# A two-block network on one core: half-height score and row products, a down projection with its wait per tile, and another order of groups within odd experts

### What does this kernel compute?

```python
# first block: mixers, then 32 experts, 4 per token, D = FF = 1024, 256 tokens
hcat = xf[tok] @ w1[e] + b1[e]
act = h_glu * sigmoid(1.702 * h_glu) * (h_lin + 1)
y = act @ w2[e] + b2[e]
# second block, layer 0: 16 query heads of 64 on 2 key heads, window 128, 16 meta tokens + 256
s = q . k * 64**-0.5 - slope * distance      # masked, softmax with a sink, then . v
# layer 1: state-space scan, 32 heads, written as one masked product per head
y[t] = sum_{s<=t} exp(cs[h, t] - cs[h, s]) * (C[t] . B[s]) * dt[s] * x[s]
# both layers end in a gated feed-forward: up (1024 -> 2 x 2816), conv of 3, gelu * linear, down
```

### Which lines change?

The decay rows are copied to partitions 64 to 95 too, by one product and one ScalarE copy, and heads are handled in pairs: the even head's row product uses rows 0 to 63, the odd one's rows 64 to 127, issued in turn. The scores of layer 0's attention do the same with the two key halves, and are issued ahead of the values of the pair before. The down projection of both feed-forwards waits per gated tile. An expert with an odd number of groups takes a pair first, then the single one (3: 2,1 instead of 1,2; 5: 2,1,2 instead of 1,2,2), save the first expert. Experts with three groups are at places 0, 4 and 22; the one with five is at place 13.

```diff
+def parts(at, n):
+    pairs = [2] * (n // 2)
+    if n % 2 == 0:
+        return pairs
+    return [1] + pairs if at == 0 else pairs[:1] + [1] + pairs[1:]
...
-    for _g in range(-(_n % 2), _n, 2):
-        ITEMS.append((_at, list(range(STARTS[_at] + max(_g, 0), STARTS[_at] + _g + 2)), _g <= 0, _g + 2 >= _n))
+    _g = 0
+    for _size in parts(_at, _n):
+        _first = STARTS[_at] + _g
+        ITEMS.append((_at, list(range(_first, _first + _size)), _g == 0, _g + _size == _n))
+        _g += _size
...
-            for s in range(2):
-                ins = act.activation(kz[64 * s:64 * s + 64, s, :], o[64 * s:64 * s + 64, 0:L], ACT.Copy)
-            ins.then_inc(free, 1)
+            act.activation(k0[:, :], o[:, 0:L], ACT.Copy).then_inc(free, 1)
...
             act.wait_ge(sem("dt_step"), 6)
+            act.activation(csr[64:64 + SH, :], bank[64:64 + SH, 4, 0:L], ACT.Copy)
...
-                pe.wait_ge(sem("ffn_act"), at.ffn)
                 at.a = a2
-                project_deep(pe, at, 2, FT // 2, lambda k: actF[:, k, a2:], L, done=result_sum, a=a2)
+                project_deep(pe, at, 2, FT // 2, lambda k: actF[:, k, a2:], L, done=result_sum, a=a2,
+                             first=lambda k: pe.wait_ge(sem("ffn_act"), at.ffn - FT + k + 1))
...
-            def swa_scores(i):
-                if i >= 3:
-                    pe.wait_ge(sem("swa_masked"), i - 2)
...
-                        mm = pe.matmul(bank[:, b, t0:t0 + t0 + P], q0[:, j, t0:t0 + P], kz[:, s, 0:t0 + P], start=True, stop=True)
...
+            def swa_scores(j):
+
+                if j >= 1:
+                    pe.wait_ge(sem("swa_masked"), 2 * j)
...
+                for t0 in (0, P) if j < 8 else (0,):
+                    for s in range(2):
+                        half = slice(64 * s, 64 * s + 64)
+                        if j < 8:
+                            mm = pe.matmul(bank[:, (2 * j + s) % 3, t0:t0 + t0 + P], q0[half, j, t0:t0 + P], k0[half, 0:t0 + P],
+                                           start=True, stop=True)
...
                 if j >= 1:
                     swa_turn(2 * j - 2)
+                if j < 9:
+                    swa_scores(j)
                 if j >= 2:
                     swa_values(j - 2)
-                if j < 9:
-                    swa_scores(2 * j)
                 if j >= 1:
                     swa_turn(2 * j - 1)
-                if j < 9:
-                    swa_scores(2 * j + 1)
...
+            pe.matmul(bank[64:64 + SH, 4, 0:L], ident[0:SH, 0:SH], csr[0:SH, :], start=True, stop=True)
...
-                for c, (t0, n) in enumerate(TOK[0:2]):
-                    mm = pe.matmul(bank[:, ROW_BANKS[h % 3], SEG[c]:SEG[c] + L - t0],
-                                   cst("ident", h, 1).to_broadcast([P, P]), csr[:, t0:L],
-                                   start=True, stop=True)
-                mm.then_inc(sem("ssm_rows"), 1)
+            def ssm_row_pair(heads):
+
+                for h in heads:
+                    ssm_ready(h)
                 for c, (t0, n) in enumerate(TOK[0:2]):
+                    for h in heads:
+                        half = slice(64 * (h % 2), 64 * (h % 2) + 64)
+                        mm = pe.matmul(bank[:, ROW_BANKS[h % 3], SEG[c]:SEG[c] + L - t0],
+                                       cst("ident", 64 * (h % 2) + h, 1)[half, :].to_broadcast([64, P]), csr[half, t0:L],
+                                       start=True, stop=True)
+                        if c == 1:
+                            mm.then_inc(sem("ssm_rows"), 1)
...
-            for h in range(3):
-                ssm_rows(h)
+            ssm_row_pair((0, 1))
+            ssm_row_pair((2,))
             for n in range(ST):
-                for h in (2 * n + 3, 2 * n + 4):
-                    if h < SH:
-                        ssm_rows(h)
+                ssm_row_pair([h for h in (2 * n + 3, 2 * n + 4) if h < SH])
```

More of the change, by code:

```diff
@@ L704, in program @@
         q0 = take(KT, T)
-        kz = take(2, L)
+        k0 = take(L)
         q_end = take(8, META)
@@ L1929, in _ @@
             pool.wait_ge(sem("x2_ready"), KT)
-            pool.memset(kz[64:128, 0, :], 0.0).then_inc(sem("kz_cleared"), 1)
-            pool.memset(kz[0:64, 1, :], 0.0).then_inc(sem("kz_cleared"), 1)
-            pool.wait_ge(sem("kz_cleared"), 2)
             for n in range(8):
@@ L2504, in _ @@
             q_read = at.out
-            def swa_scores(i):
-                if i >= 3:
-                    pe.wait_ge(sem("swa_masked"), i - 2)
-                b = i % 3
-                if i < HEADS2:
-                    j, s = i // 2, i % 2
-                    pe.wait_ge(sem(f"bank_read{(q_read + j) % NL}"), (q_read + j) // NL + 1)
-                    for t0 in (0, P):
-                        mm = pe.matmul(bank[:, b, t0:t0 + t0 + P], q0[:, j, t0:t0 + P], kz[:, s, 0:t0 + P], start=True, stop=True)
-                else:
-                    mm = pe.matmul(bank[:, b, 0:L], q_end[:, :, :].rearrange("p j t -> p (j t)"), kz[:, i - HEADS2, :], start=True, stop=True)
-                mm.then_inc(sem("swa_scores"), 1)
+            def swa_scores(j):
+                if j >= 1:
+                    pe.wait_ge(sem("swa_masked"), 2 * j)
+                if j < 8:
+                    pe.wait_ge(sem(f"bank_read{(q_read + j) % NL}"), (q_read + j) // NL + 1)
+                for t0 in (0, P) if j < 8 else (0,):
+                    for s in range(2):
+                        half = slice(64 * s, 64 * s + 64)
+                        if j < 8:
+                            mm = pe.matmul(bank[:, (2 * j + s) % 3, t0:t0 + t0 + P], q0[half, j, t0:t0 + P], k0[half, 0:t0 + P],
+                                           start=True, stop=True)
+                        else:
+                            mm = pe.matmul(bank[:, (2 * j + s) % 3, 0:L], q_end[half, :, :].rearrange("p j t -> p (j t)"),
+                                           k0[half, :], start=True, stop=True)
+                        if t0 == P or j == 8:
+                            mm.then_inc(sem("swa_scores"), 1)
             def swa_turn(i):
@@ L2542, in swa_values @@
                 mm.then_inc(sem("swa_pv"), 1)
-            pe.wait_ge(sem("kz_cleared"), 2)
             for j in range(10):
@@ L2603, in _, with ssm_ready @@
             mm.then_inc(sem("ssm_cb"), 1)
-            def ssm_rows(h):
+            def ssm_ready(h):
                 if h % 4 == 0:
```

### What did one profiled run look like?

The page is one execution under the profiler, slowest core; times in us unless marked ns, Lnnn a source line. Parts: engine busy times, 40 slices in busy tenths (PEclk is TensorE's granted clock), DMA queues, the critical chain, the costliest instruction groups (busy, mean ns, idle before and its releaser), DMA issues.

```text
span 2705.6 us, 36385 instructions
## 1 busy us (share of the span) xinstructions
PE 2440.2 (90%) x15128; PEld 1612.5 (60%) x15128; DVE 762.5 (28%) x1853; ACT 556.7 (21%) x1381; POOL 49.6 (2%) x71
## 2 busy tenths in 40 slices
PE   6999997898988987989797768999999999999998
PEld 4785875686333433433332226877887788678887
DVE  1010346622111111111111004733440335624431
ACT  2110112412211211212111013542111221512110
POOL 0000000000000000000000000100000000100000
PEclk9999999997998998999998789999999999989999
DMA  8132252053999999899999995323434333023432
GB/s 318 63 131 88 94 201 95 32 219 114 369 420 420 401 421 394 340 420 420 421 420 421 421 421 199 115 88 117 148 116 139 134 141 139 32 78 125 155 113 90
DMA packets 86935, 608.36 MB, mean 225 GB/s; under 512 B 9552, under 2 KB 11728, under 8 KB 16080
## 3 DMA queue, kind: packets, MB, share of 16 engines
q1 hardware_dynamic: 86224, 602.49, 56.5%
q0 software_dynamic: 400, 2.46, 0.2%
q10 hardware_dynamic: 144, 1.05, 0.1%
HBM read 604.91 MB, written 1.05 MB: 224 GB/s over the span
## 4 chain that ended last, share of the span: by engine, by line
PE 69%; SPq 12%; DMA 12%; DVE 4%; ACT 2%; issue 1%; DVEq 0%; POOL 0%; ACTq 0%
PE bank L505 28%; SPq L792 11%; PE bank L535 10%; DMA arena<-in_w_e 8%; PE bank L2276 8%; PE bank L519 4%; PE bank L2295 3%; DMA ring<-in_w_e 3%; PE bank L2062 2%; PE bank L2449 1%; PE bank L2088 1%; DMA ring<-in_w_ada 1%; PE bank L2226 1%; PE bank L2242 1%; PE bank L2500 1%
## 5 line engine op out<-in xcount | busy, mean ns | idle before, releaser
L505 PE MATMUL bank<-arena,ring 128*128 128x272 f32 (+3 forms) x3200 | 762.0, 400 | 6.1 <-issue 3.0
L505 PEld LDWEIGHTS bank<-arena,ring 128*128 128x128 f32 x3200 | 609.1, 191 | 152.0 <-issue 50.5
L2276 PE MATMUL bank<-arena 128*32 128x512 f32 x2184 | 281.3, 630 | 50.5 <-DMA arena<-in_w_e 50.4
L535 PE MATMUL bank<-arena,ring 128*128 128x272 f32 (+2 forms) x1216 | 278.4, 393 | 6.0 <-DVE arena L1703 6.0
L535 PEld LDWEIGHTS bank<-arena,ring 128*128 128x128 f32 x1216 | 234.8, 194 | 49.6 <-DVE arena L1703 6.9
L1573 DVE TENSOR_TENSOR arena<-bank,arena 128x256 f32<-128x256 f32 x56 | 23.8, 425 | 826.8 <-PE bank L2255 796.4
L2276 PE MATMUL bank<-ring,arena 128*32 128x512 f32 x1400 | 183.1, 634 | 45.3 <-DMA ring<-in_w_e 45.2
L2276 PEld LDWEIGHTS bank<-arena 128*32 128x32 f32 x2184 | 60.2, 112 | 206.6 <-DMA arena<-in_w_e 104.5
L1689 DVE SCALAR_TENSOR_TENSOR arena<-arena,par 128x272 f32<-128x272 f32 (+1 forms) x296 | 148.8, 503 | 10.5
L2295 PE MATMUL bank<-arena 128*32 128x256 f32 x1824 | 121.4, 412 | 27.9 <-DMA arena<-in_w_e 25.4
L1011 ACT ACTIVATE arena<-bank 32x256 f32<-32x256 f32 x224 | 84.0, 375 | 249.2 <-PE bank L2295 246.8
(11 more groups left out here) (403 smaller groups left out, 2172.7 us busy)
## 6 DMA issues: line engine op xcount, KB each, us to landing
arena<-in_w_e SPq DMA_DIRECT2D x222, 1024.0 KB, 25.9
ring<-in_w_e SPq DMA_DIRECT2D x162, 1024.0 KB, 25.9
ring<-in_w_up SPq DMA_DIRECT2D x44, 1024.0 KB, 4.8
ring<-in_w_l SPq DMA_DIRECT2D x37, 1024.0 KB, 4.8
ring<-in_w_ada SPq DMA_DIRECT2D x24, 1024.0 KB, 6.3
ring<-in_w_proj SPq DMA_DIRECT2D x24, 1024.0 KB, 4.8
ring<-in_w_down SPq DMA_DIRECT2D x32, 704.0 KB, 4.0
ring<-in_w_merge SPq DMA_DIRECT2D x16, 1024.0 KB, 4.8
```

The costliest lines, as they stand in the source:

```text
L505: mm = pe.matmul(o[:, a:n], ring[:, s, k * 256 + c * P:k * 256 + (c + 1) * P], rhs(k), start=(k == 0), stop=(k == KT - 1))
L535: mm = pe.matmul(o[:, a:n], ring[:, s, k * P:(k + 1) * P], rhs(part * kt + k), start=(part == 0 and k == 0), stop=(part == parts - 1 and k ...
L2276: mm = pe.matmul(bank[q * GROUP:(q + 1) * GROUP, 4 + g % 2, :], xe[:, (g // CHUNK) % 2, k, s:s + GROUP], w[:, q * 512:(q + 1) * 512], star ...
```

### How long did it take before?

| what | value |
|---|---|
| time, median of 3 | 2710.03 us |
| profiled execution: its own time, its span | 2707.41 us, 2705.6 us |
| TensorE busy, mean granted clock | 2440.2 us (90%), 0.951 |
| VectorE busy, ScalarE busy | 762.5 us, 556.7 us |
| experts, first matrix (L2276), 56 groups | 281.3 + 183.1 us busy |
| experts, second matrix (L2295), 56 groups | 121.4 + 112.3 us busy |
| one 1 MB expert unit each, 384 of them | 402.65 MB in all |
| attention of layer 0, 1736 to 1793 us | TensorE 52.17, VectorE 43.60 us busy |

### What was expected?

TensorE was taken to bound the kernel outside the experts, the weight stream inside them, both around the five-group expert. The terms 8 + 5.5 + 6 + 5 = 24.5 us gave 2685.5 us, range 2674 to 2698.

### Faster or slower?

About level: a run takes 0.29% less time than it did.

The changed kernel takes 2703.22 us (median of eight, 2700.51 to 2706.42) against 2711.96 us for the one before (eight, 2709.2 to 2713.61): ratio 0.9971, 95% interval 0.9961 to 0.998. It is 8.7 us faster; 24.5 were forecast, and the range ended at 2698.

A forecast was written before the change was run, and what follows sets the result against it.

The forecast's parts named there:

- 8 in the state-space scan: State-space scan: 16 row pairs would free about 12 us of TensorE, of which 8 us were counted.
- 5.5 in the attention: Layer 0's attention: nine pairs free about 6.5 us of TensorE, of which 5.5 us were counted.
- 6 at the down projections: Both feed-forwards: two waits for the last gated tile, 6.0 us together, go because 21 other products come first.
- 5 in the experts: Five-group expert: a pair done while weights arrive hides one more first matrix (8.3 us); 5 us counted, three-group experts nothing.
- a pair of heads now takes 3.6 us and VectorE with its handovers needs about 3.1, so I count 8 us: State-space scan: VectorE's need of about 3.1 us per head pair limits the gain to 8 us, not 12.
- two half-height products overlap: TensorE: two 64-row products issued as a pair cost about 1.0 to 1.1 times one product.
- the strongest way to be slower: Scan: TensorE's gaps grow, the granted clock falls, the stage lengthens by 30 us, giving 2724 us; slower had chance 0.02.
- each row pair's wait for the later exponential: Scan: each row pair waits for the later of two exponentials, widening TensorE's gaps; starts the 30 us slowdown, slower 0.02.
- the sum had 0.7: Attention: one head's two score products take about 0.76 us in steady flow; nine pairs free about 6.5 us.
- nine pairs free about 6.5 us, and VectorE (43.6 of 57 us) leaves room: Attention: pairing the scores frees about 6.5 us of TensorE and VectorE does not limit it; 5.5 us counted.
- 4 to 8 were forecast: Five-group expert: with the pair first, the release of its slots comes 4 to 8 us earlier.

### Why was the prediction wrong?

The change was forecast to give 24.5 us (8 in the state-space scan, 5.5 in the attention, 6 at the down projections, 5 in the experts) and gave 8.7.

**The main cause is the scan: forecast 8 us shorter, it became 9.5 us longer** (the first C.B product to the norm spread: 66.9 us before, 76.4 after). With the scan's part alone put back the kernel took 2695.02 us, so this part costs 8.2 us of the measured time; 8 gained were forecast, and this difference of 16.2 us is as large as the whole miss (15.8). The step that failed is "a pair of heads now takes 3.6 us and VectorE with its handovers needs about 3.1, so I count 8 us": it compared the loads of two engines and took the larger for the new pace. That two half-height products overlap was right (about 0.9 us for two heads' rows, 0.8 for one before), but the 3.6 us were neither engine's load. They were a chain that passes to and fro: TensorE's row for head 2n+3, VectorE's clamp of it, VectorE's weights for head 2n+1, which stand behind that clamp in its program, TensorE's result for heads 2n and 2n+1 (one pair), and the next rows behind it. The second head's rows (2n+4) ran beside VectorE's part of this chain. Making the pair cheaper turned 0.7 us of products into waiting: the wait ahead of a result grew from 0.34 to 1.04 us (15.9 us of such waits in the scan, 3.7 before), and the pair stayed at 3.60 us. This was shown by turning two VectorE operations round, weights ahead of the clamp, with TensorE's work untouched: these waits fell to 1.2 us in all, the pairs to 2.67 and 3.39 us, and the kernel took 2685.85 us.

**That the scan lost time, instead of gaining none, has two parts.** The C.B product (C times B, formed once for four heads, so in every second pair) stood between the two heads' rows, beside VectorE's work; the change put it ahead of both, into the chain. Such pairs went from 3.36 or 3.89 us to 4.24 or 4.50 at full clock: 4.2 us over six pairs. Put behind the pair, the product cost nothing, all pairs took 3.07 or 3.60 us, and the kernel took 2689.26 us. The other part is the clock: at the start of the scan it was at the lower of its two levels (0.50) for about 20 us instead of 6, while TensorE was busy 2.96 of 4 us. The first two pairs took 2.9 us more than such pairs took at full clock. The start ahead of the first result took another 2.4 us, 1.9 of which went when the C.B product stood behind the pair, at the same lower clock. 4.2 + 2.9 + 2.4 = 9.5. With throwaway products in the waits of the first pairs the clock rose about 7 us sooner and the results took 57.6 us instead of 60.0. The prediction named the clock as the strongest way to be slower, at 30 us; it cost about 3. Its trigger, each row pair's wait for the later exponential, did not come about: the changed kernel's scan has one wait for an exponential, 1.5 us at the start (0.3 before).

**The attention was forecast at 5.5 us and gave 0.2.** Its products did shrink, from 1.42 to 0.86 us for two heads (0.56 a pair, where the sum had 0.7). The step that failed is "nine pairs free about 6.5 us, and VectorE (43.6 of 57 us) leaves room": it took a faster product for a faster turn. The change also issued scores ahead of the values, where they wait for ScalarE's copy of the query tile; the turn fell by 0.12 us only (6.63 to 6.51). With scores behind the values it took 6.13 us. Eight turns of 0.5 us would be 4 us of the forecast, but even then the whole attention took 63.7 us, and the kernel's time did not change (2703.31 us). The turns gave 1.4 us, and 1.3 us were lost in the drain, the last heads behind the query tiles, where TensorE waits for VectorE (2.62 us, 2.90 before): it took 17.1 us at a mean clock of 0.70 instead of 15.8 at 0.89. Five other runs with the same attention took 15.0 to 17.1 us there, so this loss is no fixed price of the change.

**The down projections were right.** 6 us were forecast. The two waits of 3.1 us vanished, since 21 other products come ahead of the last gated tile; the first feed-forward's stretch fell from 334.7 to 331.5 us.

**The experts were right in size and mechanism.** 5 us were forecast; the experts went from 973.8 to 969.0 us, and with the single group first again to 973.5, the kernel to 2707.52 us (4.3 slower). A pair worked off while the five-group expert's weights arrive lets its slots go earlier, by 5.6 us (4 to 8 were forecast), and the stream ran at a share of 1.01 instead of 0.95 from 1100 to 1150 us.

Open is where the rest of the measured time lies. The profiled executions differ by 2.4 us only, the medians by 8.7: the profiled execution before took 4.6 us less than its kernel's median, the one after 1.8 us more. And with the scan put back, the three other parts gave 15.7 us (16.5 were forecast), of which the stretches above show 11.2. Stretches with the same code took up to 3 us more or less from one profile to the next (96.0 to 99.2 us between the experts and the attention). The mean granted clock alone does not order them: this stretch took 98.0 us at 0.965 before the change and 96.0 at 0.964 with the throwaway products.

### What carries over to other kernels?

Before counting a cheaper product as time, follow one round of the loop across the engines: who starts last, and what that waits for. If the round is a chain and not a load, work beside it is free cover, and moving anything from beside it into it, even as a by-product of grouping, costs its full length. The order of one engine's program can make such a chain; ask whether each operation has to stand ahead of the next (17 us here, for one swapped pair of lines). The two changes need each other: with full-height rows a pair of 3.60 us held only 0.34 us of waiting, so the swap alone could hardly have given more than the 3.7 us of such waits in that scan (an estimate; it was not run), and the halving as it was done here made the scan longer.

### What did the runs show of the hardware?

Two float32 products of 64 rows each, on different halves of the array and into different banks, took about 1.1 times one full-height product of the same width, and less than 0.6 of two (0.90 us against 0.80 and 1.60 for 416 columns a head). The Trainium skill, TensorEngine Tiling (Array Packing), Key Properties, says that different tiles can load weights and multiply in parallel; the rows agree. Going over to half-height products cost nothing visible: the 258-column product ahead of them (L2646) was followed after 0.54 us by a half-height one (L2638) and by a full-height one (L2623) alike.

At the start of the scan the granted clock stayed at 0.50 through some 10 us with TensorE busy 2.96 of every 4; in its middle, where TensorE was busy 2.96 of every 4 us as well, it stayed at 1.00. There the waits did not bring a high clock down; at the start, where throwaway products in the waits let it rise about 7 us sooner, they kept a low one from rising.
